# Four light experts side by side, 32 slots each, in the last expert stage of a diffusion trunk step

**Profiler page.** The page is one execution under the profiler, slowest core; times in us unless marked ns, Lnnn a source line. Parts: engine busy times, 40 slices in busy tenths (PEclk is TensorE's granted clock), DMA queues, the critical chain, the costliest instruction groups (busy, mean ns, idle before and its releaser), DMA issues.

```text
span 1398.0 us, 17305 instructions
## 1 busy us (share of the span) xinstructions
PE 1343.8 (96%) x7140; PEld 743.5 (53%) x7140; DVE 473.5 (34%) x1067; ACT 286.2 (20%) x514; POOL 32.1 (2%) x30
## 2 busy tenths in 40 slices
PE   9999999999988899999999988999999999999996
PEld 4786585444434688775444424854444356444433
DVE  3787514111114797624112113141111144111113
ACT  3311024111103122224111103241111035111102
POOL 0001310000000000010000000100000000000000
PEclk9999999999999999999999999999999999999999
DMA  9997999999999995789999999889999998999995
GB/s 384 420 398 271 421 420 414 428 427 427 428 428 418 422 406 227 264 357 407 428 426 428 428 428 419 349 364 414 427 428 428 427 419 359 407 426 428 427 427 210
DMA packets 55654, 554.37 MB, mean 397 GB/s; under 512 B 6097, under 2 KB 8081, under 8 KB 9233
## 3 DMA queue, kind: packets, MB, share of 16 engines
q1 hardware_dynamic: 53792, 551.19, 94.7%
q10 hardware_dynamic: 1778, 2.01, 0.4%
HBM read 551.08 MB, written 2.10 MB: 396 GB/s over the span
## 4 chain that ended last, share of the span: by engine, by line
PE 79%; DMA 16%; DVE 2%; ACT 1%; SPq 1%; issue 0%; POOL 0%; DVEq 0%; POOLq 0%
PE bank L773 26%; PE bank L719 14%; PE bank L797 13%; DMA ring<-in_moe_w 10%; PE bank L738 5%; DMA ring<-in_w_ada 4%; PE bank L756 4%; PE bank L679 3%; PE bank L565 2%; DMA ring<-in_hy_w_in 2%; PE bank L693 2%; PE bank L549 1%; PE bank L1022 1%; PE bank L906 1%; PE bank L629 1%; PE bank L623 1%
## 5 line engine op out<-in xcount | busy, mean ns | idle before, releaser
L773 PE MATMUL bank<-ring,hT 128*64 128x512 f32 x1024 | 225.3, 594 | 0.0
L773 PE MATMUL bank<-ring,arena 128*64 128x512 f32 x896 | 199.6, 595 | 22.3 <-DMA ring<-in_moe_w 22.3
L797 PE MATMUL bank<-ring,arena 128*64 128x512 f32 x896 | 198.5, 595 | 0.0
L1533 DVE TENSOR_TENSOR rows<-rows,bank 128x512 f32<-128x512 f32 x32 | 22.0, 688 | 456.5 <-PE bank L773 456.5
L773 PEld LDWEIGHTS bank<-ring,hT 128*64 128x64 f32 x1024 | 72.1, 137 | 139.3 <-issue 137.6
L773 PEld LDWEIGHTS bank<-ring,arena 128*64 128x64 f32 x896 | 63.8, 137 | 150.7 <-issue 128.3
L797 PEld LDWEIGHTS bank<-ring,arena 128*64 128x64 f32 x896 | 61.7, 137 | 116.9 <-issue 115.2
L1552 DVE SCALAR_TENSOR_TENSOR yv_rest<-bank,arena,yv_big 128x512 fp32r<-128x512 f32 x64 | 48.0, 750 | 199.9 <-ACT yv_big L1221 199.9
L719 PE MATMUL bank<-hT,ring 128*128 128x256 f32 x512 | 112.0, 380 | 0.3 <-DMA ring<-in_hy_w_in 0.3
L719 PEld LDWEIGHTS bank<-hT,ring 128*128 128x128 f32 x512 | 96.6, 190 | 15.1 <-issue 2.2
L1221 ACT ACTIVATE yv_big<-bank,arena 128x512 fp32r<-128x512 f32 x64 | 44.0, 688 | 281.0 <-PE bank L797 281.0
(11 more groups left out here) (227 smaller groups left out, 1375.8 us busy)
## 6 DMA issues: line engine op xcount, KB each, us to landing
ring<-in_moe_w SPq DMA_DIRECT2D x152, 2048.0 KB, 18.5
ring<-in_w_ada SPq DMA_DIRECT2D x96, 1024.0 KB, 14.8
ring<-in_moe_w SPq DMA_DIRECT2D x48, 1024.0 KB, 23.6
arena<-in_moe_w SPq DMA_DIRECT2D x16, 1024.0 KB, 14.6
arena<-in_moe_w SPq DMA_DIRECT2D x8, 2048.0 KB, 9.7
ring<-in_hy_w_in SPq DMA_DIRECT2D x12, 1024.0 KB, 27.3
ring<-in_hy_w_out SPq DMA_DIRECT2D x4, 1024.0 KB, 14.0
ring<-in_gla_w_v SPq DMA_DIRECT2D x4, 1024.0 KB, 26.2
```

What stands on the lines that cost most here:

```text
L773: last = mm(bank[4 + kind][SLOTS * e:SLOTS * e + SLOTS, :], x[:, k, at:at + SLOTS], w[:, kk, e, :], start=k == 0, stop=k == KD - 1)
L797: last = mm(bank[6 + q // 2][SLOTS * e:SLOTS * e + SLOTS, :], hidT[:, f, SLOTS * e:SLOTS * e + SLOTS], w[:, ff, e, :], start=f == 0, stop= ...
L1533: tt(sil[:], sil[:], bank[5][:], ALU.mult).then_inc(s(pre + "hid_ready"), 1)
```

**Timings so far.**

| what | value |
|---|---|
| time, median of 3 runs | 1402.37 us (1401.28 to 1403.22) |
| the profiled execution's own time | 1400.19 us |
| its span, first to last instruction | 1398.0 us |
| TensorE (PE) busy | 1343.8 us, 96% |
| VectorE (DVE) busy | 473.5 us, 34% |
| ScalarE (ACT) busy | 286.2 us, 20% |
| read from the main memory | 551.08 MB, 396 GB/s over the span |
| mean granted TensorE clock | 0.995 of full |

**Task.**

```python
def hier_moe(h, w_rg, w_re, w1, w3, w2):          # h: 256 tokens x 1024
    pg = softmax(xt @ w_rg)                        # 4 groups
    p_grp, g_idx = top_k(pg, 1)                    # one group for each token
    le = (xt @ w_re)[..., its group]               # 4 experts in it
    pe_top, e_idx = top_k(softmax(le), 2)          # two experts for each token
    combine = one_hot(expert) * p_grp * pe_top / sum(pe_top)
    hid = silu(xt @ w1[x]) * (xt @ w3[x])          # each expert x: 1024 -> 512, twice
    y = (hid * combine) @ w2[x]                    # 512 -> 1024, summed over experts
```

**Change tried.** The change keeps the pairs in the first three expert stages. In the fourth (`QUADS = (3,)`) it orders the experts by their number of tokens and puts the four lightest of twelve side by side, with 32 slots each (`QUAD_SLOTS`), as one unit. The stage then has six pairs and one quad. The experts 0, 1, 8 and 9 (pairs 0 and 1) are not moved (`FIXED`).

- The weights of the fourth stage lie in a new array `moe_q`, one matrix of an expert after the other, not two experts interleaved. A transfer of 2 MB now brings one whole matrix of one expert; slab q is half q // 2 of expert q % 2, and the stream takes them in the order 0, 2, 1, 3.
- The home is used for pair 2's w2 and not its w1.
- SyncE reads the expert numbers from `order` ahead of each pair from pair 2 on, after a wait for `order_known`.
- VectorE works out the order (`order_experts`), between `comb` and the number of rounds, and permuted copies `rank0` and `comb0`.
- The quad's matmuls have 32 stationary columns and go to four parts of the bank. Its w1 and w3 are four transfers of 2 MB each, its w2 eight of 1 MB, first all first halves.
- In all four stages the three semaphores are raised after each half of a matrix (two slabs) and no longer after each slab; if an expert of the quad had over 32 tokens, a further round would follow; `ada_rows` moves ahead of the work on `comb`.

```diff
+FIXED, ORDERED = 2, EXPERTS - 4
+QUAD = PAIRS - 2
+QUAD_SLOTS = 32
+QUADS = (3,)
+UNITS_TO = [sum(QUAD + 1 if i in QUADS else PAIRS for i in range(n)) for n in range(5)]
...
+        if i in QUADS:
+            experts = [("moe", i, p, kind, q) for p in range(QUAD) for kind in range(3)
+                       for q in ((0, 2, 1, 3) if p else range(SLABS)) if p or kind < 2]
+            experts += [("moe", i, p, kind, 2 * h + e) for kind in range(2) for p in (QUAD, QUAD + 1) for e in range(2)
+                        for h in range(2)]
+            experts += [("moe", i, p, 2, 2 * h + e) for h in range(2) for p in (QUAD, QUAD + 1) for e in range(2)]
...
-    return what[0] == "moe" and what[2:4] == (2, 0)
+    return what[0] == "moe" and what[2:4] == (2, 2 if what[1] in QUADS else 0)
...
+    last = what[0] == "moe" and what[3] == 2 and what[2] >= (QUAD if what[1] in QUADS else PAIRS - 1)
+    return what[0] == "moe" and what[2] > 0 and not last
...
-    return in_halves(what) and what[4] % 2 == 1
+    return in_halves(what) and (what[4] >= 2 if what[1] in QUADS else what[4] % 2 == 1)
...
-                return USED[what[3]], primed(SLABS * (PAIRS * what[1] + what[2]) + what[4] + 1)
+                return USED[what[3]], primed(2 * (UNITS_TO[what[1]] + (min(what[2], QUAD) if what[1] in QUADS else what[2])) + what[4] // 2 + 1)
...
+                if what[0] == "moe" and what[1] in QUADS and what[2] >= FIXED and what[3:] == (0, 0):
+                    i, p = what[1:3]
+                    sp.wait_ge(s("order_known"), QUADS.index(i) + 1)
+                    for e in range(2):
+                        n = (PAIRS - FIXED) * e + p - FIXED
+                        expert[p, e] = sp.value_load(order[0:1, n:n + 1], min_val=EXPERTS * QUADS.index(i),
+                                                      max_val=EXPERTS * QUADS.index(i) + EXPERTS - 1)
...
+                for h in range(2):
+                    ws = weights(kind, h)
+                    for kk in range(4):
+                        k = 4 * h + kk
+                        if kk % 2 == 0:
+                            ready(k // 2)
+                        for o, (at, m) in enumerate(cols):
+                            last = mm(bank[4 + kind][m * o:m * o + m, :], x[:, k, at:at + m], ws[o][kk] if i not in QUADS else ws[o][:, kk, :],
+                                      start=k == 0, stop=k == KD - 1)
                     last.then_inc(s(pre + USED[kind]), 1)
...
+                        out = []
+                        for pp in (p, p + 1) if quad else (p,):
+                            for q in (2 * h, 2 * h + 1):
+                                slot, begun, times = where["moe", i, pp, kind, q]
+                                pe.wait_ge(s(f"full{begun}"), 16 * times)
+                            out += halves(i, kind, lambda q: ring[where["moe", i, pp, kind, q][0]])[h]
...
+            def order_experts(i):
+                N, each = ORDERED, [P, ORDERED, 2, PAIRS - FIXED]
+                chain(v.tensor_copy(two(o_key12), later(o_key)))
+                chain(tt(o_cmp, o_key12.unsqueeze(1).broadcast_to([P, N, N]), o_key12.unsqueeze(2).broadcast_to([P, N, N]),
+                         ALU.is_ge))
+                chain(v.reduce_sum(o_pos, o_cmp, AX.X))
...
+                ordered(two(o_id), iota[:, 0:EXPERTS])
+                ts(order[0:1, :], o_id[0:1, :], EXPERTS * QUADS.index(i) - 1.0, None, ALU.add).then_inc(s("order_known"), 1)
+                for values, out in ((rank, rank0), (comb, comb0)):
+                    for g in range(G):
+                        ordered(later(out[:, g]), values[:, g])
+                chain(ts(o_quad, o_pos, 2.0 * QUAD - 2 * FIXED + 0.5, float(SLOTS * QUAD_SLOTS), ALU.is_gt, ALU.mult))
```

More of the change, by code:

```diff
@@ L441, in _ @@
             sp.dma_start(vec[:], a["vec"]).then_inc(s("vec_loaded"), 16)
-            last = {}
+            last, expert = {}, {}
             for what, slot, nth in stream:
@@ L490, in _ @@
                 last[slot] = freed(what)
+                if what[0] == "moe":
+                    _, i, p, kind, q = what
+                    chosen = expert[p, q % 2] if i in QUADS and p >= FIXED else None
                 if in_halves(what):
[L492 to L495, removed]
+                    if second_half(what):
+                        if i in QUADS:
+                            n = EXPERTS * QUADS.index(i) + PAIRS * (q % 2) + p if chosen is None else chosen
+                            both = expert_matrix(kind, n)
+                        else:
+                            both = pair_matrix(i, kind, q // 2, p)
+                        sp.dma_start(ring_all[:, SLAB * (slot - 1):SLAB * (slot + 1)], both.rearrange("o p n -> p (o n)")) \
                             .then_inc(s(f"full{slot - 1}"), 16)
@@ L498, in _ @@
                 if what[0] == "moe":
-                    _, i, p, kind, q = what
-                    src = expert_slab(6 * (PAIRS * i + p) + 2 * kind + q // 2, q)
+                    src = slab(i, kind, q, p, chosen)
                 else:
@@ L762, in scatter, with columns, experts_in @@
                     last.then_inc(s(pre + "scattered"), 1)
[L764 to L774, removed]
+            def columns(j, quad=False):
+                if quad:
+                    return [(P * e + SLOTS * jj, QUAD_SLOTS) for jj in range(2) for e in range(2)]
+                return [(P * e + SLOTS * j, SLOTS) for e in range(2)]
+            def experts_in(pre, i, n, kind, x, cols, weights, ready):
+                for h in range(2):
[7 more added lines that the diff above has]
+                                      start=k == 0, stop=k == KD - 1)
                     last.then_inc(s(pre + USED[kind]), 1)
@@ L810, in moe_round, with weights @@
                     ada_turned(turned)
[L811 to L812 removed]
+                for p in range(UNITS_TO[i + 1] - UNITS_TO[i]):
+                    n, c, j = UNITS_TO[i] + p, p // 2, p % 2
                     nc_ = COUPLES * i + c
                     more = c < COUPLES - 1
+                    quad = i in QUADS and p == QUAD
+                    cols = columns(j, quad)
                     x = xg[c % 2]
[L817 removed]
+                    def weights(kind, h):
                         if kind == 2 and p == 0:
                             pe.wait_ge(s("first_w2_loaded"), 16 * SLABS * (i + 1))
[L820 to L824, removed]
+                            return halves(i, kind, lambda q: first_w2[i][q])[h]
+                        if homed(("moe", i, p, kind, 2 * h)):
+                            pe.wait_ge(s(f"homed{h}"), 32 * (i + 1))
+                            return halves(i, kind, lambda q: first_w2[i][q])[h]
+                        out = []
[4 more added lines that the diff above has]
+                            out += halves(i, kind, lambda q: ring[where["moe", i, pp, kind, q][0]])[h]
+                        return out
                     def gathered_for(q):
```

186 lines of the change are left out of this document (119 added, 67 removed).

**Outcome.** The edit cost 0.67% of the run time.

The changed kernel takes 1410.87 us (median, 1409.95 to 1413.43) where the kernel before takes 1401.82 us: ratio 1.0067, 95% interval 1.005 to 1.0085. On another chip it came to 1410.4 us and the same ratio, 1.0067 (1.005 to 1.0084). The forecast was 1410.4 us. The profiled execution has a span of 1407.8 us, 9.8 us above the one before. (A ratio need not be the quotient of the two medians, which here is 1.0065.)

A forecast was written before the change was run, and what follows sets the result against it. The prediction took weight transfers to bound the fourth expert stage, whose end moves only with their dry time. A longer hole (5.3 us) plus a clock fall (2.7) made +8.0 us on 1402.4, so 1410.4 us, range 1405.0 to 1413.5.

The forecast's parts named there:

- The bound: Fourth expert stage: the end moves with the last weight's landing, which moves only with time the transfers are dry.
- The hole: Second dry stretch of the fourth stage's transfers: 1203.7 to 1211.0 us, 7.3 us where it was 2.0, so +5.3 us.
- The extra transfer at 1192.7 us: Early fourth-stage transfer into slots of pair 0's w3: adds 4.91 us to the queue, which lasts to 1203.7 us.
- The clock: Quad's waits make the clock fall; the last half of w2 takes 6.2 us in place of 3.5: +2.7 us.
- rival 1: Clock holds in the quad, or its fall costs nothing at the end: +5.3 us, 1407.7 us; chance 0.28.
- The quad's matmuls: 32-column matmuls in the quad: 0.112 us each, 192 in 21.4 us, about what one pair costs.
- Rival 2: Quad's 32-column matmuls do not run four abreast, 0.217 us each: +15 to +20, 1417 to 1422 us; chance 0.04.
- The quad's own stall: Quad's w3: last transfer waits for all of w1 at half speed, 2.3 us late: 1412.7 us; chance 0.08.
- The ordering and SyncE's reads: Fourth stage: VectorE's ordering, 5.6 us, is hidden; SyncE's reads, 2.8 us at most, cost nothing, at most 1 us.
- Both nothing; between 0 and 2 us over the kernel: Counts per half matrix, and the adaLN copy moved in the first three stages: taken as nothing, 0 to 2 us.
- The sum: Whole kernel: 5.3 + 2.7 = +8.0 us on 1402.4 us, giving 1410.4 us.
- Rival 3: Fourth stage's second dry stretch closes, -2.0 us: 1400.4 us at full clock, 1403.1 with it down; chance 0.08.

The follow-up runs named there:

- run 3: Changed kernel with 11 dummy float32 matmuls ahead of the quad's w1 and again ahead of its w3; 1412.19 us, ratio 1.0068.
- run 1: Changed kernel with pair 2's w1 in the home again and its w2 in the ring; 1407.22 us, ratio 1.0039.
- run 2: Changed kernel with its new layout but eight pairs and no quad in the fourth stage; 1413.13 us, ratio 1.0066.
- run 11: Kernel before, pairs only, home used for second half of pair 2's w1 and first of its w3 in all stages; 1398.54 us, ratio 0.998.
- run 5: Changed kernel with 5 dummy matmuls between the quad's halves of w2; 1410.99 us, ratio 1.006.
- run 4: Changed kernel with 3 dummy matmuls between the quad's halves of w2; 1409.22 us, ratio 1.0049.
- run 7: Changed kernel with the list of quad stages empty, all four stages in pairs with the old layout; 1402.99 us, ratio 1.0013.
- run 8: As run 7, with the home's transfers as two of 2 MB again, not four of 1 MB; 1403.3 us, ratio 1.001.
- run 10: As run 9, with second half of pair 2's w1 and first of its w3 in the home, 5 dummy matmuls in the tail; 1403.8 us, ratio 1.0015.
- run 9: Changed kernel, pairs 0 to 5 of fourth stage in half-matrix order, 1 MB transfers, pair 2's w1 in the home; 1408.13 us, ratio 1.0046.

**Why the prediction was right, and where it was off.**

- **The bound.** TensorE does not set the end of this stage: right. The trace has 428 GB/s from 1230 to 1330 us, before 427, and run 3 shows 19 us of TensorE's time to be free.
- **The hole.** 7.3 us predicted from 1203.7 to 1211.0 us; 7.5 us measured, 1.2 us later as the whole stage is. Its cause, pair 1's w1 coming free only as a whole, holds: SyncE's issue follows the end of that matrix by 0.2 us. That half a matrix would have come free sooner is read from this; no run changes the release alone with w2 in the home. Runs 1, 2 and 11 fit: the hole moves with the home, is there without a quad, and in pairs its closing is a gain. How much time the hole costs is less well shown: run 1 gives back 2 to 4 us and not 5.3. The extra transfer at 1192.7 us (1194.1 measured) bridged 4.9 us of it.
- **The clock.** The fall ahead of the last half was right, and its size: 2.7 predicted, 2.5 measured between landing and end, 1.4 to 2.3 by the instructions alone. w1 took 8.7 and w3 9.05 us where I had 9.8. So the clock did not hold. But the other half of rival 1, that the fall costs nothing at the end, is not refuted by end-to-end times: run 5 takes the fall away and measures 1411.0 us. The reading that a fall comes 3.0 or 3.1 us after the last matmul was too simple: in this profile the three falls come 2.1, 4.8 and 2.3 us after it, and runs 2 and 4 have falls after waits of 2.0 to 2.7 us. The rule of the Trainium skill ("TensorE: Matmul & The Clock Gate", section "HAM oscillation — how this bites in real kernels") speaks of bursts that start throttled after each wait for DMA, and the trace agrees: w1, w3 and the last half of w2 each began at a granted clock of 0.50 after waits of 12.5, 11.1 and 4.6 us. In runs 2 and 4 the trace differs: the matmuls began at full clock after the wait, and it fell 0.7 to 1.2 us later.
- **The quad's matmuls.** 0.112 us each predicted; 3.64 us for 32 is 0.114. Rival 2 falls. The quad's own stall, up to 2.3 us, did not come: the transfers missed 0.2 us near 1365.
- **The ordering and SyncE's reads.** VectorE's idle time ahead of the first hidden product went from 13.27 to 8.71 us, so some 4.6 us of it were used up, and nothing waited. The issue after the reads came 0.2 us after its slot was free. Nothing, as said.
- **The step that missed** is the sentence "Both nothing; between 0 and 2 us over the kernel", on the coarser counts and the moved copy. Runs 7 and 8 measure 1.4 to 1.8 us: inside that range, but the sum took nothing. The argument, that transfers queue for 27 us anyway, did not cover it: in the third stage the 1 MB transfers go out 1.7 to 3.6 us later than before, and the stage lasts 1.9 us longer in the mean of the profiles. The forecast also has no term for the 0.8 us that the last weights lose after the hole.
- **The sum.** +8.0 predicted for the span, +9.8 measured in that pair of profiles; the medians of the result differ by 9.05 us. In the stage the two profiles are 8.6 and 7.7 us above the one before, close to 8.0, so what the sum lacks lies mostly ahead of the stage. The measured 1410.87 lies 0.5 us from the forecast partly because the median of the kernel before came out 0.55 us lower than the one that I added to.
- **Rival 3**, the hole closed, would have needed slots by 1202.0 us; run 10 provides them by other means and comes to 1403.8 us, not to 1400.4. In the stage it is 1.3 us above the kernel before and not 2.0 below: at 422 GB/s the 1 MB transfers take back 2 us, as in run 9, and the rest is in the last transfers and the tail. What runs 7 and 8 measure comes on top.

**What to carry to other kernels.**

Where a stage is bound by its transfers, time saved on the matrix engine is worth nothing until it shortens what comes after the last landing; look for stretches in which the transfers are dry, and ask which release ends each one. A change of layout that makes a transfer hold more of one operand also makes its slots come free later and its first use start later: both ends of a buffer's life count, and the ring must be read slab by slab. When an engine is relieved, its waits grow, and the clock can fall just ahead of the work that is on the path. A count made coarser can delay releases also in stages that the change is not about.

**What the runs showed that I had not expected.**

- The granted clock fell to 1.2 GHz also where TensorE had waited only 2.0 us (1378.1 to 1380.1 us in run 2, and 1.98 us in run 4), and there it fell after the matmuls had begun again; it did not where the wait was 0.93 us (run 5).
- Transfers of 1 MB in place of 2 MB ran at 422 and not 427 GB/s over 100 us (runs 9 and 10), 1.2%.
- Executions of one kernel spread by 2 to 7 us (1398.3 to 1405.1 for the kernel before in 29 runs of one set), so a term of 2 us needed the profile and not the medians.
- The first 1 MB issue near the third stage's end came at the same time after the stage's start, within 0.01 us, in all profiles of the old code, so a shift of 1.7 us stands out there, where the medians hardly show it.
